# First adaLN round in two column halves, with the first z tiles begun on half of the K chunks

## The chip, the cores and the metric

The kernel runs on one core of a Trainium2 chip. The metric is the time in microseconds (us) of one execution on the device, the median over runs. The engines are TensorE (PE in the profile, its weight loads PEld), VectorE (DVE), ScalarE (ACT), GpSimd (POOL) and SyncE (SP), which issues most of the transfers; the 16 DMA engines of the core serve all queues. Everything is float32 but for a few routing tables, and a float32 matmul is two rows of the PE in the trace.

## The reference

One decoder block on 512 tokens of width 1024. A conditioning vector c gives six modulation vectors; the first two, shift sh1 and scale sc1, act on the normed input. Then comes the projection z, a gated causal convolution beside a gated spatial unit, an output projection, and 32 experts of which each token uses two.

```python
c_act = jax.nn.silu(c)
mod = c_act @ w_ada[l] + b_ada[l]                       # 1024 -> 6 * 1024
sh1, sc1, gt1, sh2, sc2, gt2 = jnp.split(mod, N_MOD, axis=-1)
h = modulate(rms_norm(x, g_mix[l]), sh1, sc1)           # h * (1 + scale) + shift
z = h @ w_in[l]                                         # 1024 -> 2048
y_conv = conv_module(z[..., :1024], ...)                # a * sigmoid(g), 31 taps, layer norm, silu
y_sgu = chunked_sgu(z[..., 1024:], ...)
x = x + gt1 * (jnp.concatenate([y_conv, y_sgu], axis=-1) @ w_out[l])
h = modulate(rms_norm(x, g_ffn[l]), sh2, sc2)
x = x + gt2 * hier_moe(h, ...)
return rms_norm(x, g_final)
```

## The kernel before, in words

Each engine has its own instruction stream, written out by hand; semaphores order them. K, the width of 1024 that z sums over, is cut into KC = 8 chunks of 128.

**Loads.** SP issues in this order: x in four tiles of 512 KB; eight units of 1 MB of `w_ada` (round 0: unit n is K chunk n by the 2048 columns of sh1 and sc1); `win_a` and `win_g`, 2 MB each (the columns of `w_in` for the two halves of the convolution input); units 8 to 10, `win_v`, units 11 and 12, `win_u`, the rest. The units go through five buffers (`ada_buf`), so unit 5 waits until unit 0 is used (`ada_used`), and so on. ACT issues small constants (`consts_in`, L660).

**Round 0.** `ada(n)` on the PE multiplies the silu of c, repeated over 32 columns (`c_rep`), with unit n: four matmuls, one for each 512 columns, each in its own group of 32 columns of the array, all eight units added up in bank 4. Between the first four, x is turned (7 transposes a tile, L1228). DVE adds the bias (`mod_rows`, L845), the PE turns the row into columns (L1245), DVE makes `mod1_nat` and `a1_col` (L854, L858), and DVE and ACT scale and shift the eight chunks of `h_t` (L865, L648).

**z tiles.** `z_tile(n)`, 16 tiles of eight matmuls of 128x512 (L1270, L1267). Tiles 0 to 7 are pairs of a and g for the convolution, in banks 0 to 3: after tile 1 ACT takes the sigmoid of g (L671) and then scales units of round 1 (`ada_scale`, L665), DVE multiplies (`glu`, L871) and runs the 31 taps of the convolution, one instruction a tap (`conv`, L888). Each later `glu(i)` waits for sigmoid i and stands in DVE's stream behind taps: 18 of channel tile 0, `glu(1)`, 18 of tile 1, `glu(2)`, 16 of both, `glu(3)`, the last 10 of both, then `sgu_weights` (L936). On the PE, behind z tile 7, eight transposes of the spatial weights (L1322); behind z tile 8, row sums (L1335) that wait for `sgu_weights`. After the z tiles come the second part of the layer norm (L931 on DVE waits for `ln_spread_of`, L1305, on the PE), the output projection and the experts.

## Time and profile before

| | us |
|---|---|
| median of 3 runs | 529.69 (526.3 to 536.53) |
| the profiled execution, its time | 529.76 |
| its span in the trace | 528.0 |
| PE busy in it | 469.6 |
| DVE busy in it | 235.1 |

The span runs from the first to the last instruction in the trace; 1.8 us of the execution lie around it. The profiled execution is at the median. Times in the views are counted from the start of the span.

### The profile page before, as it was taken

What the parts mean: (1) busy time and instruction counts of PE and PEld (TensorE: products, weight loads), DVE (VectorE), ACT (ScalarE), POOL (GpSimd) and SP (SyncE); (2) the same over time, 40 slices, a digit from 0 to 9 for tenths busy, and PEclk for the clock granted to TensorE, in tenths of its full rate; (3) what the DMA queues carried; (4) which work ended last, traced back from release to release, by engine and by line L of the source; (5) the groups of instructions that cost most, each with busy time, mean ns of one, the idle gap of its engine ahead of it and who ended that gap; (6) DMA issues with size and microseconds to landing.
All of it is one profiled execution on the core that took longest, in us unless ns stands there. A gap on an engine that the chain in (4) does not pass through costs nothing.

```text
span 528.0 us, 7396 instructions
## 1 busy us (share of the span) xinstructions
PE 469.6 (89%) x2541; PEld 234.7 (44%) x2541; DVE 235.1 (45%) x485; ACT 190.1 (36%) x418; POOL 145.3 (28%) x129
## 2 busy tenths in 40 slices
PE   0859999899999999999899999269999999999893
PEld 0314444444434344564455555035555555555441
DVE  2130799999998442456412222102222222211127
ACT  6120433746331322335433444024444443334213
POOL 8100576699400000001323323102222222221100
PEclk9988999999999999998989999779999999999998
DMA  8999954558408990015699999998999999999666
GB/s 323 422 392 388 385 209 144 163 202 306 172 0 337 421 423 15 40 79 200 220 367 379 367 379 394 399 413 321 379 369 389 376 381 393 385 391 418 265 218 274
DMA packets 35195, 159.70 MB, mean 302 GB/s; under 512 B 6836, under 2 KB 8372, under 8 KB 19774
## 3 DMA queue, kind: packets, MB, share of 16 engines
q1 hardware_dynamic: 25952, 147.33, 72.4%
q0 software_dynamic: 5408, 8.43, 4.8%
q10 hardware_dynamic: 3774, 3.14, 1.8%
q8 instruction: 35, 0.57, 0.4%
q14 instruction: 26, 0.21, 0.1%
HBM read 154.94 MB, written 12.85 MB: 318 GB/s over the span
## 4 chain that ended last, share of the span: by engine, by line
PE 74%; DMA 14%; DVE 6%; issue 2%; ACT 2%; SPq 1%; DVEq 0%; POOLq 0%
PE ps L1470 21%; PE ps L1270 16%; PE ps L1362 10%; PE ps L1482 9%; DMA ring<-in_w_up 6%; PE ps L1267 4%; PE ps L1462 3%; DMA ring<-in_w_in 3%; DMA ring<-in_w_ada 2%; PE ps L1403 2%; DVE ps L888 1%; PE ps L1383 1%; PE ps L1453 1%; PE ps L1476 1%; DMA ring<-y_rows 1%
## 5 line engine op out<-in xcount | busy, mean ns | idle before, releaser
L1470 PE MATMUL ps<-ring,work 128*64 128x256 f32 x928 | 116.1, 403 | 4.2 <-ACT work L777 2.6
L777 ACT ACTIVATE work<-ps,mod_col,a_col 128x64 f32<-128x64 f32 x256 | 79.4, 416 | 97.4 <-PE ps L1462 97.4
L1270 PE MATMUL ps<-ring 128*128 128x512 f32 x192 | 86.7, 612 | 2.8 <-DMA ring<-in_w_in 2.8
L1470 PEld LDWEIGHTS ps<-ring,work 128*64 128x64 f32 x928 | 66.2, 139 | 42.5 <-issue 5.5
L888 DVE SCALAR_TENSOR_TENSOR ps<-ring,conv_c,ps 128x512 f32<-128x512 f32 x116 | 80.7, 750 | 1.2
L529 POOL TENSOR_TENSOR ring<-ring 128x2048 f32<-128x2048 f32 x14 | 64.3, 4596 | 57.0 <-ACT ring L665 55.7
L566 POOL DMA_INDIRECT y_rows<-work x32 | 33.4, 1043 | 141.6 <-DVE work L1102 136.0
L1093 DVE TENSOR_TENSOR work<-work,ps 128x128 f32<-128x128 f32 x32 | 9.3, 289 | 124.0 <-ACT work L783 124.0
L1482 PE MATMUL ps<-ring,work 128*64 128x512 f32 x256 | 60.4, 592 | 0.8 <-DVE work L1097 0.8
L1270 PEld LDWEIGHTS ps<-ring 128*128 128x128 f32 x192 | 37.2, 196 | 51.3 <-issue 46.3
L1362 PE MATMUL ps<-work 128*128 128x512 f32 x128 | 57.3, 598 | 0.5 <-DVE work L982 0.5
L558 POOL DMA_INDIRECT work<-xn_rows,work x32 | 30.5, 953 | 36.0 <-DVE work L1089 19.6
L1102 DVE TENSOR_TENSOR work<-ps,work 128x512 f32<-128x512 f32 x33 | 22.9, 693 | 36.8 <-PE ps L1482 36.8
L1362 PEld LDWEIGHTS ps<-work 128*128 128x128 f32 x128 | 23.5, 190 | 30.4 <-issue 27.4
L665 ACT ACTIVATE ring<-ring,c_col 128x2048 f32<-128x2048 f32 x16 | 31.3, 1996 | 8.4 <-DMA ring<-in_w_ada 8.4
L1462 PE MATMUL ps<-ident,work 64*128 64x64 f32 x256 | 23.4, 234 | 8.0 <-DMA work<-xn_rows,work 7.6
L1482 PEld LDWEIGHTS ps<-ring,work 128*64 128x64 f32 x256 | 18.5, 135 | 24.3 <-issue 18.1
L1267 PE MATMUL ps<-ring 128*128 128x512 f32 x64 | 28.2, 595 | 0.0
L548 POOL CAST work<-tok_id 128x128 f16<-128x128 f32 x1 | 0.3, 326 | 100.2 <-PE ps L1362 100.2
L783 ACT ACTIVATE work<-ps 128x128 f32<-128x128 f32 x32 | 8.9, 279 | 48.5 <-PE ps L1470 48.5
L1210 PE MATMUL ps<-ring 128*32 128x512 f32 x64 | 9.9, 706 | 17.7 <-DMA ring<-in_w_ada 17.7
L1083 DVE TENSOR_TENSOR work<-slot_iota,work 128x512 f16<-128x512 f32 x32 | 22.0, 691 | 4.7 <-issue 2.3
(214 smaller groups left out, 400.6 us busy)
## 6 DMA issues: line engine op xcount, KB each, us to landing
ring<-in_w_down SPq DMA_DIRECT2D x32, 1024.0 KB, 19.7
ring<-in_w_gate SPq DMA_DIRECT2D x28, 1024.0 KB, 18.2
ring<-in_w_up SPq DMA_DIRECT2D x28, 1024.0 KB, 20.5
ring<-in_w_ada SPq DMA_DIRECT2D x24, 1024.0 KB, 9.6
ring<-in_w_in SPq DMA_DIRECT2D x4, 2048.0 KB, 20.1
work<-in_w_out SPq DMA_DIRECT2D x1, 4096.0 KB, 15.8
work<-in_w_gate SPq DMA_DIRECT2D x4, 1024.0 KB
work<-in_w_up SPq DMA_DIRECT2D x4, 1024.0 KB
```

The source lines that it names most:

```text
L529: pool.tensor_tensor(total, total, ada_buf(ADA_BUF[n]), ALU.add).then_inc(ada_used, 1)
L558: pool.indirect_dma_start(tokens_at(b).rearrange("p k n -> p (k n)"), None, xn_rows, bass.IndirectOffsetOnAxis(row_idx[0:SLOTS, r, 0:1], 0 ...
L566: pool.indirect_dma_start(y_rows, bass.IndirectOffsetOnAxis(row_idx[:, r, 1:2], 0), y_exp[:, b], None, bounds_check=4 * S - 1, oob_is_err= ...
L665: act.activation(ada_buf(b), ada_buf(b), ACT.Copy, scale=c_col[:, k:k + 1]).then_inc(ada_scaled, 1)
L777: last = act.activation(dst[:, k, :], ps[:, bank, k * SLOTS:(k + 1) * SLOTS], ACT.Identity, bias=mod_col[:, 0, k:k + 1], scale=a2_col[:, k ...
L888: ins = dve.scalar_tensor_tensor(y_cat[:, i, :] if k == TAPS - 1 else ps[:, 4 + i % 2, :], y_pad[:, i, k:k + S], conv_c[:, i, k:k + 1], ps ...
L1267: last = pe.matmul(ps[:, bank, :], h_t[:, k, part], w[:, k, :], start=(k == 0), stop=(k == KC - 1))
L1270: last = pe.matmul(ps[:, bank, :], w[:, k, part], h_t[:, k, :], start=(k == 0), stop=(k == KC - 1))
L1362: last = pe.matmul(ps[:, bank, :], y_cat[:, m, t * P:(t + 1) * P], wout_sb[:, m, h * HALF:(h + 1) * HALF], start=(m == CT), stop=(m == CT ...
L1462: last = pe.transpose(ps[:, bank, k * SLOTS:(k + 1) * SLOTS], tokens_at(b)[:, k, :], ident[part, part])
L1470: last = pe.matmul(ps[SLOTS * j:SLOTS * (j + 1), bank, 0:2 * P].rearrange("p (g f) -> p g f", g=2), src[:, k, :], w[:, :, k, j, :], start= ...
L1482: last = pe.matmul(ps[SLOTS * j:SLOTS * (j + 1), bank, :], src[:, f * SLOTS:(f + 1) * SLOTS], w[:, f, j * HALF:(j + 1) * HALF], start=(f = ...
```

## The change

Round 0 is cut in two halves of 512 columns of sh1 and the same 512 of sc1. A unit of round 0 is now two K chunks by one half, still 1 MB, brought by two transfers of 512 KB, so units 0 to 3 hold half 0 and units 4 to 7 half 1. The four matmuls of a unit go to four column groups by (chunk of the two, shift or scale), so that each sum stands in two groups; half 0 goes to bank 4, half 1 to bank 6. The bias is added by two matmuls with one row each at the end of a half, DVE only copies the row out, and `turn_mod0` turns it and adds the two groups with eight matmuls against two columns of the identity. A half gives four K chunks of `h_t`.

`win_a` and `win_g` are loaded in two halves of four K chunks, the first ones after unit 3, the second ones after unit 7. The PE turns all of x first. Then the z tiles 0 to 3 are done in parts (`z_part`), the PE doing units 4 to 7 between them. The constants that ACT issued ahead of the first sigmoid (`load_consts`) are issued behind it and behind the three scalings that follow.

The core of the diff (empty lines and renumbered waits on `mod_rows_ready` left out):

```diff
--- before.py
+++ after.py
@@ -372,2 +372,6 @@
+        def ada_landed(n):
+            return sum(32 if m < KC else 16 for m in range(n + 1) if ADA_BUF[m] == ADA_BUF[n])
         def load_expert(eng, e):
@@ -400,6 +404,16 @@
                 r, k = n // KC, n % KC
+                if not r:
+                    half, k = n // T, 2 * (n % T)
+                    unit = ada_buf(b).rearrange("p (k v m) -> p k v m", k=2, v=2)
+                    for v in range(2):
+                        at = v * D + half * HALF
+                        sp.dma_start(unit[:, :, v], ada_v[:, k:k + 2, at:at + HALF]).then_inc(ada_in[b], 16)
+                    return
                 sp.dma_start(ada_buf(b), ada_v[:, k, r * ROUND:(r + 1) * ROUND]).then_inc(ada_in[b], 16)
-            for n in range(KC):
-                ada_unit(n)
+            def win_half(q, dst, first, late):
+                ks = slice(KC // 2 * late, KC // 2 * late + KC // 2)
+                sp.dma_start(dst[:, ks], win_dram[:, ks, first:first + CW]).then_inc((win_late if late else win_in)[q], 16)
             def win_block(q, dst, first):
@@ -407,4 +421,7 @@
-            win_block(0, win_a, 0)
-            win_block(1, win_g, CW)
+            for late in range(2):
+                for n in range(T * late, T * late + T):
+                    ada_unit(n)
+                win_half(0, win_a, 0, late)
+                win_half(1, win_g, CW, late)
             for n in range(KC, KC + 3):
@@ -638,3 +655,3 @@
-                act.wait_ge(mod_rows_ready, r + 1)
+                act.wait_ge(mod_rows_ready, r + 2)
                 for q, v in pairs:
@@ -644,5 +661,5 @@
-            act.wait_ge(a1_ready, 1)
             act.wait_ge(xnt_ready_act, KC // 2)
             for k in range(1, KC, 2):
+                act.wait_ge(a1_ready, 2 * k // KC + 1)
                 act.activation(h_t[:, k, :], h_t[:, k, :], ACT.Identity, bias=mod1_nat[:, 0, k:k + 1],
@@ -651,3 +668,4 @@
-            for dst, src in (
+            def load_consts():
+              for dst, src in (
                 (w_sgu_raw, sgu_w[0].rearrange("h t s -> t h s")),
@@ -658,3 +676,3 @@
                 (b_router[:, G:NR], b_fine.rearrange("l g e -> l (g e)").to_broadcast([P, NE])),
-            ):
+              ):
                 act.dma_start(dst, src).then_inc(consts_in, 16)
@@ -663,3 +681,3 @@
                 k, b = n % KC, ADA_BUF[n]
-                act.wait_ge(ada_in[b], 16 * ADA_BUF[:n + 1].count(b))
+                act.wait_ge(ada_in[b], ada_landed(n))
                 act.activation(ada_buf(b), ada_buf(b), ACT.Copy, scale=c_col[:, k:k + 1]).then_inc(ada_scaled, 1)
@@ -673,2 +691,4 @@
                     ada_scale(n)
+                if i == 0:
+                    load_consts()
             for par in range(2):
@@ -840,6 +860,3 @@
-                if r:
-                    dve.wait_ge(ada_summed, r)
-                else:
-                    dve.wait_ge(ada_used, KC)
+                dve.wait_ge(ada_summed, r)
                 dve.tensor_tensor(rows, ps[:, bank, :], bada_sb[:, r, :], ALU.add).then_inc(mod_rows_ready, 1)
@@ -848,3 +865,23 @@
             dve.wait_ge(xn_turned, 2)
-            mod_rows(0, mod0, 4)
+            def mod0_rows(h):
+                dve.wait_ge(ada_used, T * (h + 1))
+                dve.tensor_copy(mod0[h], ps[:, 4 + 2 * h, :]).then_inc(mod_rows_ready, 1)
+            def mod0_cols(h):
+                dve.wait_ge(conv_c_turned, 2 + h)
+                link(dve.tensor_copy(mod1_nat[:, :, T * h:T * h + T],
+                                     ps[:, 5, 0:2 * T].rearrange("p (j v) -> p v j", j=T)))
+                dve.wait_ge(conv_c_ready, 1)
+                dve.scalar_tensor_tensor(a1_col[:, T * h:T * h + T], mod1_nat[:, 1, T * h:T * h + T], 1.0,
+                                         conv_c[:, :, TAPS + 5 + h], ALU.add, ALU.mult).then_inc(a1_ready, 1)
+                dve.wait_ge(a1_ready, h + 1)
+                dve.wait_ge(xnt_ready_dve, KC // 2)
+                for k in range(T * h, T * h + T, 2):
+                    dve.tensor_scalar(h_t[:, k, :], h_t[:, k, :], a1_col[:, k:k + 1], mod1_nat[:, 0, k:k + 1],
+                                      ALU.mult, ALU.add).then_inc(h_dve, 1)
+            mod0_rows(0)
             dve.wait_ge(conv_c_turned, 1)
@@ -852,16 +889,5 @@
                             ).then_inc(conv_c_ready, 1)
-            dve.wait_ge(mod0_turned, 1)
-            link(dve.tensor_copy(mod1_nat[:].rearrange("p v (h j) -> p (v h) j", h=2),
-                                 ps[:, 5, :].rearrange("p (j q m) -> p q j m", j=4, q=4)[:, :, :, 0]))
-            dve.wait_ge(conv_c_ready, 1)
-            dve.scalar_tensor_tensor(a1_col[:].rearrange("p (h j) -> p h j", h=2),
-                                     mod1_nat[:, 1, :].rearrange("p (h j) -> p h j", h=2), 1.0,
-                                     conv_c[:, :, TAPS + 5:TAPS + 7].rearrange("p j h -> p h j"),
-                                     ALU.add, ALU.mult).then_inc(a1_ready, 1)
-            dve.wait_ge(a1_ready, 1)
-            dve.wait_ge(xnt_ready_dve, KC // 2)
-            for k in range(0, KC, 2):
-                dve.tensor_scalar(h_t[:, k, :], h_t[:, k, :], a1_col[:, k:k + 1], mod1_nat[:, 0, k:k + 1],
-                                  ALU.mult, ALU.add).then_inc(h_dve, 1)
+            mod0_cols(0)
+            mod0_rows(1)
+            mod0_cols(1)
             dve.wait_ge(pool_consts, 1)
@@ -1205,11 +1231,32 @@
             pe.wait_ge(norm_ready, 1)
-            def ada(n, bank):
+            def ada(n):
-                pe.wait_ge(ada_in[ADA_BUF[n]], 16 * ADA_BUF[:n + 1].count(ADA_BUF[n]))
-                for q in range(4):
-                    last = pe.matmul(ps[32 * q:32 * q + 32, bank, :], c_rep[:, n, :],
-                                     ada_buf(ADA_BUF[n])[:, q * HALF:(q + 1) * HALF],
-                                     start=(n == 0), stop=(n == KC - 1))
+                pe.wait_ge(ada_in[ADA_BUF[n]], ada_landed(n))
+                half = n // T
+                for i in range(2):
+                    k = 2 * (n % T) + i
+                    for v in range(2):
+                        at = 32 * (2 * i + v)
+                        last = pe.matmul(ps[at:at + 32, 4 + 2 * half, :], c_rep[:, k, :],
+                                         ada_buf(ADA_BUF[n])[:, (2 * i + v) * HALF:(2 * i + v + 1) * HALF],
+                                         start=(k < 2), stop=(k == KC - 1), skip_group_check=True)
+                if n % T == T - 1:
+                    pe.wait_ge(bada_in, 64)
+                    pe.wait_ge(pool_consts, 1)
+                    for v in range(2):
+                        q = 32 * (2 * v + half)
+                        last = pe.matmul(ps[32 * v:32 * v + 32, 4 + 2 * half, :], ones[q:q + 1, 0:32], bada_sb[q:q + 1, 0, :],
+                                         start=False, stop=True, skip_group_check=True)
                 last.then_inc(ada_used, 1)
+            def turn_mod0(h):
+                pe.wait_ge(mod_rows_ready, h + 1)
+                if h:
+                    pe.wait_ge(a1_ready, 1)
+                for j in range(4):
+                    for i in range(2):
+                        last = pe.matmul(ps[:, 5, 2 * j:2 * j + 2], mod0[h][:, j * P:(j + 1) * P],
+                                         ident[:, 64 * i:64 * i + 64:32], start=(i == 0), stop=(i == 1), skip_group_check=True)
+                last.then_inc(conv_c_turned, 1)
             def ada_total(r, bank):
@@ -1224,3 +1271,2 @@
             for t in range(T):
-                ada(t, 4)
                 pe.wait_ge(xn_ready, t + 1)
@@ -1233,4 +1279,4 @@
             last.then_inc(xn_turned, 1)
-            for n in range(T, KC):
-                ada(n, 4)
+            for n in range(T):
+                ada(n)
             pe.wait_ge(rows_in, 16 * 7)
@@ -1242,6 +1288,30 @@
             last.then_inc(conv_c_turned, 1)
-            pe.wait_ge(mod_rows_ready, 1)
-            for j in range(4):
-                last = pe.transpose(ps[:, 5, j * P:(j + 1) * P], mod0[:, j * P:(j + 1) * P], ident[:])
-            last.then_inc(mod0_turned, 1)
+            turn_mod0(0)
+            def z_part(n, ks):
+                q, w, cols = n % 2, (win_a, win_g)[n % 2], n // 2
+                pe.wait_ge((win_late if ks[0] >= KC // 2 else win_in)[q], 16)
+                for k in ks:
+                    if n == 0:
+                        pe.wait_ge(h_act if k % 2 else h_dve, k // 2 + 1)
+                    last = pe.matmul(ps[:, n, :], w[:, k, cols * P:(cols + 1) * P], h_t[:, k, :],
+                                     start=(k == 0), stop=(k == KC - 1))
+                if ks[-1] == KC - 1:
+                    last.then_inc(z_done, 1)
+            early, late = range(0, KC // 2), range(KC // 2, KC)
+            z_part(0, early)
+            ada(4)
+            z_part(1, early)
+            for n in range(5, KC):
+                ada(n)
+            z_part(2, range(0, 2))
+            turn_mod0(1)
+            z_part(2, range(2, KC // 2))
+            z_part(0, late)
+            z_part(1, late)
+            z_part(3, early)
+            z_part(2, late)
+            z_part(3, late)
@@ -1262,4 +1332,2 @@
                 for k in range(KC):
-                    if n == 0:
-                        pe.wait_ge(h_act if k % 2 else h_dve, k // 2 + 1)
                     part = slice(cols * P, (cols + 1) * P)
@@ -1307,3 +1375,3 @@
-            for n in range(4 * CT):
+            for n in range(4, 4 * CT):
                 z_tile(n)```

The PE's instructions from its first transpose to the end of z tile 7. L1210 is `ada` before and L1240 after; L1248 the bias; L1240 before and L1286 after the turn of the convolution's constants; L1245 before and L1258 after the turn of the modulation row; L1270 and L1298, L1338 the z tiles. The kernel before:

```order
L1210 MATMUL ps<-ring 32x512 x4
L1228 MATMUL ps<-ident,work 128x128 x7
...
L1232 MATMUL ps<-ident,work 128x128 x4
L1210 MATMUL ps<-ring 32x512 x16
L1240 MATMUL ps<-ident,work 128x38 x4
L1245 MATMUL ps<-ident,work 128x128 x4
L1270 MATMUL ps<-ring 128x512 x64
L1322 MATMUL ps<-ident,work 128x128 x8
L1267 MATMUL ps<-ring 128x512 x8
L1335 MATMUL ps<-ring,ones 64x128 x8
```

The same stretch of the PE in the changed kernel:

```order
L1278 MATMUL ps<-ident,work 128x128 x4
L1240 MATMUL ps<-ring 32x512 x16
L1248 MATMUL ps<-ring,ones 32x512 x2
L1286 MATMUL ps<-ident,work 128x38 x4
L1258 MATMUL ps<-ident,work 128x2 x8
L1298 MATMUL ps<-ring 128x512 x4
L1240 MATMUL ps<-ring 32x512 x4
L1298 MATMUL ps<-ring 128x512 x4
L1240 MATMUL ps<-ring 32x512 x12
L1248 MATMUL ps<-ring,ones 32x512 x2
L1298 MATMUL ps<-ring 128x512 x2
L1258 MATMUL ps<-ident,work 128x2 x8
```

All matmuls of units 0 to 7 stood ahead of the first z matmul; now those of units 4 to 7, a bias and a turn stand among the first ten z matmuls, and a row of 22 z matmuls (L1298) and one of 32 (L1338) follow.

ACT's instructions from the copies of turned x (L635 before, L652 after) to the second sigmoid (L671 before, L689 after). The kernel before:

```order
L635 COPY ring<-ps 128x512 x4
L648 ACTIVATE ring<-ring,mod_nat,a_col 128x512 x4
L660 DMA work<-in_sgu_w 128x8x128
L660 DMA gffn_col<-in_g_ffn 128x8
...
L660 DMA b_router<-in_b_fine 128x32
L671 ACT_TABLE_LOAD
L671 ACTIVATE work<-ps 128x512
L665 ACTIVATE ring<-ring,c_col 128x2048 x3
L671 ACTIVATE work<-ps 128x512
```

The same stretch of ACT in the changed kernel:

```order
L652 COPY ring<-ps 128x512 x4
L665 ACTIVATE ring<-ring,mod_nat,a_col 128x512 x4
L689 ACT_TABLE_LOAD
L689 ACTIVATE work<-ps 128x512
L683 ACTIVATE ring<-ring,c_col 128x2048 x3
L678 DMA work<-in_sgu_w 128x8x128
L678 DMA gffn_col<-in_g_ffn 128x8
...
L678 DMA b_router<-in_b_fine 128x32
L689 ACTIVATE work<-ps 128x512
```

The six issues moved from ahead of the first sigmoid to between the first and the second.

## Rows read from the trace of the kernel before

**Rows 1.** The chain that ended last (start us, us, what), pieces of it.

```profile
2.67 12.02 DMA ring<-in_w_ada
...
22.47 14.98 DMA ring<-in_w_in
37.50 58.28 PE ps L1270 x128
...
96.44 0.69 DVE ring L871
...
216.88 1.71 PE ps L1383 x16
```

**Rows 2.** PE in order of time, until the first z tiles.

```profile
14.83 1.93 PE L1210 MATMUL ps<-ring 128*32 128x512 f32 x8 [14.83 <-DMA ring<-in_w_ada]
...
29.58 1.06 PE L1210 MATMUL ps<-ring 128*32 128x512 f32 x8 [1.42 <-DMA ring<-in_w_ada]
32.08 1.06 PE L1210 MATMUL ps<-ring 128*32 128x512 f32 x8 [1.44 <-DMA ring<-in_w_ada]
...
34.06 0.66 PE L1245 MATMUL ps<-ident,work 128*128 128x128 f32 x4 [0.55 <-DVE work L845]
37.50 23.08 PE L1270 MATMUL ps<-ring 128*128 128x512 f32 x46 [2.78 <-DMA ring<-in_w_in]
```

**Rows 3.** DVE in order of time, between the last unit and z tile 0.

```profile
33.32 0.69 DVE L845 TENSOR_TENSOR work<-ps,ring 128x512 f32<-128x512 f32 x1 [5.93 <-PE ps L1210]
...
34.76 0.17 DVE L854 COPY mod_nat<-ps 128x16 f32<-128x16 f32 x1 [0.53 <-PE ps L1245]
34.97 0.17 DVE L858 SCALAR_TENSOR_TENSOR a_col<-mod_nat,conv_c 128x8 f32<-128x8 f32 x1
35.17 1.91 DVE L865 TENSOR_SCALAR ring<-ring,a_col,mod_nat 128x512 f32<-128x512 f32 x4
```

**Rows 4.** Stretches: length; PE, PEld, DVE, ACT, POOL busy; PE clock; DMA share; GB/s.

```profile
14.00:17.00 3.00, 2.17 (x10) 0.55 (x11) 0.40 (x1) 0.00 (x0) 0.84 (x4) 1.00 1.01 421
...
33.00:37.50 4.50, 1.17 (x13) 0.74 (x9) 3.17 (x8) 2.33 (x4) 0.00 (x0) 0.93 1.05 387
...
60.00:80.00 20.00, 20.00 (x48) 8.92 (x47) 19.11 (x27) 5.26 (x4) 17.09 (x4) 1.00 0.72 256
```

**Rows 5.** Stretches of PE alone: length, PE busy, PE clock, DMA share, GB/s.

```profile
28.00:35.00 7.00, 3.32 (x28) 1.00 1.04 385
...
36.50:37.00 0.50, 0.00 (x0) 0.89 1.07 393
...
43.50:44.00 0.50, 0.50 (x2) 0.79 1.03 417
...
262.00:263.00 1.00, 0.74 (x9) 0.58 0.90 336
```

**Rows 6.** ACT and its queue in order of time.

```profile
35.18 0.40 ACTq L660 DMA_DIRECT2D work<-in_sgu_w  x1
...
48.82 1.28 ACT L671 ACT_TABLE_LOAD   x1 [10.72 <-issue]
54.60 0.60 ACT L671 ACTIVATE work<-ps 128x512 f32<-128x512 f32 x1 [4.50 <-PE ps L1270]
55.10 5.78 ACT L665 ACTIVATE ring<-ring,c_col 128x2048 f32<-128x2048 f32 x3
```

**Rows 7.** DVE in order of time, from the first glu to the end of the convolution.

```profile
55.30 0.69 DVE L871 TENSOR_TENSOR ring<-ps,work 128x512 f32<-128x512 f32 x1 [18.22 <-ACT work L671]
...
70.21 0.68 DVE L871 TENSOR_TENSOR ring<-ps,work 128x512 f32<-128x512 f32 x1
...
103.63 1.28 DVE L936 TENSOR_TENSOR ring<-ps,work 128x512 f32<-128x512 f32 x2
...
164.17 0.69 DVE L931 TENSOR_TENSOR work<-ring,ps 128x512 f32<-128x512 f32 x1 [2.16 <-PE ps L1305]
```

**Rows 8.** PE in order of time, behind z tile 7.

```profile
95.61 1.04 PE L1322 MATMUL ps<-ident,work 128*128 128x128 f32 x8
96.48 7.03 PE L1267 MATMUL ps<-ring 128*128 128x512 f32 x16
104.96 1.09 PE L1335 MATMUL ps<-ring,ones 128*64 128x128 f32 x16 [1.45 <-DVE ring L936]
```

More of the change, by code:

```diff
@@ L156, in build_block @@
         tri = work[:, 6944:7072]
-        mod0 = work[:, 0:HALF]
+        mod0 = [work[:, h * HALF:(h + 1) * HALF] for h in range(2)]
         mod1 = ring_at(4 * SLOT_W + 10400, HALF)
@@ L231, in build_block @@
         win_in = [sem(f"win_in_{n}") for n in "aguv"]
+        win_late = [sem(f"win_late_{n}") for n in "ag"]
         sgu_rows_in = sem("sgu_rows_in")
@@ L249, in build_block @@
         xnt_ready_act = sem("xnt_ready_act")
-        mod0_turned = sem("mod0_turned")
         ada_used = sem("ada_used")
@@ L424, in _ @@
             sp.wait_ge(ada_used, ROUNDS * KC)
-            sp.wait_ge(mod_rows_ready, ROUNDS)
+            sp.wait_ge(mod_rows_ready, ROUNDS + 1)
             load_expert(sp, 0)
@@ L1242, in _ @@
             last.then_inc(conv_c_turned, 1)
-            pe.wait_ge(mod_rows_ready, 1)
-            for j in range(4):
-                last = pe.transpose(ps[:, 5, j * P:(j + 1) * P], mod0[:, j * P:(j + 1) * P], ident[:])
-            last.then_inc(mod0_turned, 1)
+            turn_mod0(0)
[23 more added lines that the diff above has]
+            z_part(3, late)
             def z_tile(n):
                 bank = n % 4 if n < 2 * CT else n % 2
-                if 4 <= n < 2 * CT + 2:
+                if n < 2 * CT + 2:
                     old = n - 4
@@ L1276, in ln_centre @@
                 if pair:
-                    pe.wait_ge(mod_rows_ready, 3)
+                    pe.wait_ge(mod_rows_ready, ROUNDS + 1)
                 else:
@@ L1302, in ln_spread_of @@
                 if pair and j:
-                    pe.wait_ge(mod_rows_ready, 3)
+                    pe.wait_ge(mod_rows_ready, ROUNDS + 1)
                 part = slice(32 * j, 32 * j + 32)
@@ L1325, in _ @@
                     if n == 11:
-                        pe.wait_ge(mod_rows_ready, 2)
+                        pe.wait_ge(mod_rows_ready, ROUNDS)
                     else:
```

## The prediction

> **What bounds the kernel now.** I read the chain that ended last first [rows 1]: until 37.5 us it is loads, `w_ada` until 14.69 and `win_a` until 37.45; then 58.28 us of z matmuls without a gap; then at 96.44 it passes to DVE. The order of time of DVE [rows 7] says how near DVE is to that chain: it waits 18.22 us for the first sigmoid and starts at 55.30, and from there it has no wait worth a tenth of a microsecond until 164.17, where it waits 2.16 us for the PE; the second glu, at 70.21, shows no wait at all. So two engines run side by side from 55.3 on. They meet twice: the PE's row sums wait 1.45 us for DVE's `sgu_weights` [rows 8], and DVE waits for the PE at 162 us [rows 7]. Between these two points the PE runs through, so what moves the end is first **when DVE starts** (the end of z tile 1), then the PE's pace behind 104.96. That z tile 3 or 7 ends sooner is worth nothing by itself, since the PE then waits longer for `sgu_weights`.
>
> **The loads.** A unit of 1.05 MB takes 2.49 us at 421 GB/s, with pieces of 8 KB, and 2.71 us at 387 GB/s, with the pieces of 2 KB of `win_a` [rows 4]. The rule holds for the kernel before: unit 7 at 14.69 + 7 x 2.49 = 32.1 (it is used at 32.08 [rows 2]), `win_a` two of 2.71 later, 37.5. Now all pieces are of 2 KB. From unit 0 at 14.7 (kept) at 2.71 each: unit 3 at 22.8, first half of `win_a` 25.5, of `win_g` 28.2, units 4 to 7 at 30.9, 33.7, 36.4, 39.1, second halves 41.8 and 44.5. Later SP issues are not held: buffers 0 to 2 are free from about 24 us on, well ahead of their landing.
>
> **Half 0 to z.** Unit 3: matmuls 1.06 [rows 2] to 23.9. The bias: two column groups, at most as long as the unit's four, 1.06, to 24.9. DVE copies 0.69 to 25.6. The turn: eight matmuls with 128x128 weights and two columns; the nearest row has 36 columns, 16 instructions in 1.71 [rows 1], the four transposes before took 0.66 [rows 2]; I take 1.71, to 27.4. Then 0.17 + 0.17 + 0.54, a step of L865's four, and gaps [rows 3]: z starts at 28.4, where it started at 37.50. The turn of x and its copies are hidden: they are done while unit 0 lands.
>
> **To the end of z tile 1.** A z tile is 16 instructions in 6.90 us at the full clock (the 58.28 less 3.1 of half clock, below, by eight), 0.86 a matmul. Four matmuls to 31.8; unit 4 to 32.9; four to 36.3; unit 5 to 37.4, unit 6 to 38.5; unit 7 lands 39.1, to 40.2; bias 41.2; two matmuls 42.9; turn 44.6 (DVE's copy lies under the two); two matmuls 46.3; four of tile 0 to 49.8 and four of tile 1 to 53.2, with chunks 4 to 7 of `h_t` ready since about 45.5. The sigmoid follows 0.4 later, 53.6 against 54.60 [rows 6]: **1.0 us sooner**. The nine microseconds at the start are spent on four matmuls of z tile 2 ahead of it (3.4), units 4 to 7 (4.2), a bias and a turn (2.8), and a short wait.
>
> That is with the PE at 2.4 GHz. Before, the granted clock fell to half at 36.9, behind 2.2 us without work, and rose at 43.7 [rows 5]; 6.2 us of z ran at half and paid 3.1 us for it. Whether the new start is at half clock no row decides: with 3.32 of 7 us busy the clock stood [rows 5], but it fell at 262 with no pause above 1.3 us. If it is at half, 3.1 us come on top, of which 0.6 fill the wait for unit 7: 1.5 us later than before. I take the middle, **0.2**, and keep both ends, -1.0 and +1.5.
>
> **The gap behind z tile 8.** DVE is ready with `sgu_weights` 50.3 us after the first sigmoid (54.60 to 104.92 [rows 6, 7]), as before. The PE has, between the end of tile 1 and the row sums, 12 matmuls now where it had 16: four of tile 2 are already done. 3.44 us less, so its wait of 1.45 [rows 8] becomes **4.9 us**, wherever tile 1 ends. All that the early z matmuls gained beyond DVE's start is lost here, and the pause has a price of its own: the clock fell after 2.2 us of nothing at 34.7 [rows 5], so it should fall in this pause too. From the fall until the return at 43.7 it was 6.8 us, 6.2 of them with work, costing 3.1. If it falls 2.2 us into the pause, 4.1 of the 6.8 meet work, 2.0. Between 2.0 and 3.1 I take **2.5 us**. Behind 104.96 the PE sets the end (DVE waits for it at 164.17), so this passes through whole. Lower end 0, if the clock stands.
>
> The Trainium skill, in "TensorE: Matmul & The Clock Gate", section HAM oscillation, says the same of pauses: a PE that stands idle for the length of a DMA wait is throttled again and does its next tile cold. By that rule this pause costs; without it the sum of this part is 0. The fall at 36.9 agrees with it, the fall at 262 shows that it is not all.
>
> **The rest.** The constants move behind sigmoid 0 and three scalings: ACT is held by their issue, from 35.18 to 48.8, 13.6 us, when the queues were full [rows 6]. Now: sigmoid at 54.6, scalings to 60.9, then the issues; sigmoid 1 must be done by 70.2 for glu(1) [rows 7], so they may take 8.7 us. By then SP's backlog is nearly through (the rate falls to 256 GB/s from 60 us on [rows 4]), so I take 6 us and a cost of **0**; 13.6 would cost 4.9. What follows in the layer norm, projection and experts holds no load that waits for an absolute time, so it shifts as a whole.
>
> **Sum** against the profiled 529.76, which is at the median of the runs: 0.2 + 2.5 + 0 = 2.7, so **532.5**. With the ends of the terms, 528.8 to 534.4. A measurement of this kernel tells about 2% (10.6 us) from no change; its three runs lie from 526.3 to 536.5.
>
> **Rivals.** *Faster: transfers share less.* Unit 0 landed at 14.69 though x and it, 3.15 MB, need only about 8 us at 387 to 421 GB/s behind the issue at 2.67: some 4 us of transfers issued behind it were served first. If transfers of half the size share less, every landing is up to 4 us sooner, and with it unit 7, the end of tile 1 and DVE's start; with the clock kept in the pause the kernel gains 5, 525. For it: the wait for unit 7 is on the path. Against: `win_a`, of other pieces, was as late as the rule says. Chance 0.25, clock kept with no such gain (528.8) included.
>
> *Slower: ACT's queue.* Place: between sigmoid 0 and 1. If the six issues take more than 8.7 us, glu(1) is late, DVE stands, and all behind follows; the PE's pause grows by the same. At 13.6 us it is 4.9 + 2.7, 537. For it: one of the six alone took 5.4 us there, in a full queue; against: the queue then drains. Chance 0.2.
>
> *Slower: halved transfers move slower.* If 512 KB pieces do not keep the queue full and the rate falls to the 256 GB/s of the partly empty queue [rows 4], a unit takes 4.1 us, unit 7 lands at 51.6, 12.5 later, and the time is near 543 (10.6 of the 12.5 and 2.7 with what the PE can still do in between). The x loads have that size and the stretches behind them are full, so chance 0.05. "DMA: Bandwidth & Descriptors" of the Trainium skill, section Bandwidth, speaks for this rival: transfers should be batched to 1 MiB or more for three quarters of the peak.
>
> **How the numbers follow.** The forecast, from 529 to 534.4, has 0.5; the faster rival 0.25 (525 to 529), the ACT queue 0.2 (534 to 538), the slow transfers 0.05 (543). The range takes in all but the last and a little of the faster one: 525 to 538. Faster by over 2% (below 519.1) needs more than any case holds, 0.03; slower by over 2% (above 540.3) is the last case and a little of the ACT one, 0.06; within 2%, 0.91.
>
> **What would show it.** The first z matmul at about 28 us; sigmoid 0 at 53.6 to 55.9; a pause of the PE of about 5 us ahead of the row sums, ended by DVE's `sgu_weights`, and a granted clock of 0.5 behind it; DVE with no wait at glu(1). I am wrong if sigmoid 0 comes before 51 (loads sooner), if DVE waits at glu(1) (ACT), or if the clock stands in the pause.

## The result and the profile after

| | before | after |
|---|---|---|
| median of 4 runs, us | 529.27 (526.3 to 536.53) | 535.77 (533.21 to 537.7) |
| profiled execution, us | 529.76 | 537.23 |
| its span, us | 528.0 | 535.5 |

The ratio after to before is 1.0104 with a 95% interval of 1.0062 to 1.0147: the change costs 3.3 to 7.8 us, 5.5 at the middle. (The two medians of the table lie 6.5 apart.) The forecast was 532.5 us within 525 to 538. The way and the range hold; the loss is twice the forecast's 2.7 us.

The start of the PE, in order of time (answers to [rows 2]). L1274 and L1278 turn x, L1240 are the units, L1248 the bias, L1258 the turn of the modulation row, L1298 the z tiles in parts.

```profile
16.76 1.92 PE L1240 MATMUL ps<-ring 128*32 128x512 f32 x16
20.24 1.06 PE L1240 MATMUL ps<-ring 128*32 128x512 f32 x8 [1.56 <-DMA ring<-in_w_ada]
22.95 1.93 PE L1240 MATMUL ps<-ring 128*32 128x512 f32 x8 [1.65 <-DMA ring<-in_w_ada]
24.82 1.92 PE L1248 MATMUL ps<-ring,ones 1*32 1x512 f32 x4
26.67 0.64 PE L1286 MATMUL ps<-ident,work 38*128 38x38 f32 x4
27.63 3.57 PE L1258 MATMUL ps<-ident,work 128*128 128x2 f32 x16 [0.32 <-DVE work L870]
32.34 5.42 PE L1298 MATMUL ps<-ring 128*128 128x512 f32 x8 [1.13 <-DVE ring L883]
...
42.32 2.78 PE L1240 MATMUL ps<-ring 128*32 128x512 f32 x24
45.03 1.05 PE L1248 MATMUL ps<-ring,ones 1*32 1x512 f32 x4
46.01 1.98 PE L1298 MATMUL ps<-ring 128*128 128x512 f32 x4
47.83 1.84 PE L1258 MATMUL ps<-ident,work 128*128 128x2 f32 x16
...
108.56 1.97 PE L1403 MATMUL ps<-ring,ones 128*64 128x128 f32 x16 [4.68 <-DVE ring L962]
```

The loads came as forecast: unit 3 at 22.95 (22.8 forecast), and units 5 to 7 were all there when the PE came to them. But the same instructions take about twice as long in half 0 as in half 1: the last unit 1.93 against 1.06 for an undisturbed one, the bias 1.92 against 1.05, the turn 3.57 against 1.84. The granted clock says why (stretches of PE alone: length, PE busy, clock, DMA share, GB/s; answers to [rows 5]):

```profile
21.00:22.00 1.00, 0.31 (x4) 1.00 1.06 387
22.00:23.00 1.00, 0.04 (x4) 0.61 1.06 389
...
35.00:36.00 1.00, 1.00 (x3) 0.56 1.10 395
36.00:37.00 1.00, 1.00 (x4) 1.00 1.00 373
...
106.00:107.00 1.00, 0.00 (x0) 1.00 1.02 434
107.00:108.00 1.00, 0.00 (x0) 0.78 0.36 148
...
114.00:115.00 1.00, 1.00 (x3) 0.81 0.57 98
```

It fell at 22.2, in the wait for unit 3, and came back at 35.9. A granted clock of 0.50 is 1.2 GHz and one of 1.00 is 2.4 GHz, and that factor of two accounts for nearly all of the difference. The second fall, at 107.6, is in the pause ahead of the row sums, and lasts to 114.4. DVE and ACT, in order of time (answers to [rows 6, 7]):

```profile
58.40 0.60 ACT L689 ACTIVATE work<-ps 128x512 f32<-128x512 f32 x1 [5.47 <-PE ps L1298]
58.41 0.41 ACTq L678 DMA_DIRECT2D work<-in_sgu_w  x1
...
64.49 0.88 ACTq L678 DMA_DIRECT2D b_router<-in_b_fine  x1
68.70 0.60 ACT L689 ACTIVATE work<-ps 128x512 f32<-128x512 f32 x1 [4.03 <-PE ps L1298]
```

```profile
59.10 0.69 DVE L897 TENSOR_TENSOR ring<-ps,work 128x512 f32<-128x512 f32 x1 [7.98 <-ACT work L689]
...
74.01 0.68 DVE L897 TENSOR_TENSOR ring<-ps,work 128x512 f32<-128x512 f32 x1
...
107.22 1.28 DVE L962 TENSOR_TENSOR ring<-ps,work 128x512 f32<-128x512 f32 x2
...
170.57 0.69 DVE L957 TENSOR_TENSOR work<-ring,ps 128x512 f32<-128x512 f32 x1 [2.96 <-PE ps L1373]
```

The first z matmul starts 5.2 us sooner than before, and yet DVE starts 3.8 us later, 59.10 against 55.30. At `sgu_weights` the delay is 3.6. At the second layer-norm product it is 6.4, 170.57 against 164.17: the pause and its half clock added 2.8. At the end of the span it is 7.5. The profiled execution is one of the two longer ones of four (537.23 and 537.7 against 534.31 and 533.21), so these steps add up to more than the 5.5 of the ratio.

### The profile page after: what moved, and what is told of

It reads as the page before. It is cut to its first block, busy times and chain, and to the rows that moved or that the text cites. A ratio compares the mean times of both kernels' runs of the same rounds, so it can differ in the third digit from the quotient of the medians.

```text
span 535.5 us, 7487 instructions
## 1 busy us (share of the span) xinstructions
PE 478.0 (89%) x2577; PEld 241.8 (45%) x2577; DVE 236.2 (44%) x488; ACT 190.0 (35%) x418; POOL 145.6 (27%) x129
## 4 chain that ended last, share of the span: by engine, by line
PE 67%; DVE 14%; DMA 11%; SPq 3%; issue 2%; ACT 2%; DVEq 0%; POOLq 0%
PE ps L1538 21%; PE ps L1430 10%; PE ps L1550 9%; DVE ps L914 8%; DMA ring<-in_w_up 6%; PE ps L1338 5%; PE ps L1335 4%; PE ps L1298 4%; PE ps L1530 3%; DMA ring<-in_w_ada 2%; SPq L411 2%; PE ps L1471 2%; PE ps L1451 1%; PE ps L1521 1%; DMA ring<-y_rows 1%
## 5 line engine op out<-in xcount | busy, mean ns | idle before, releaser
L1338 PE MATMUL ps<-ring 128*128 128x512 f32 x128 | 56.1, 594 | 0.0
L575 POOL DMA_INDIRECT work<-xn_rows,work x32 | 30.6, 955 | 36.0 <-issue 18.5
L1128 DVE TENSOR_TENSOR work<-ps,work 128x512 f32<-128x512 f32 x33 | 22.8, 692 | 36.8 <-PE ps L1550 36.8
L1338 PEld LDWEIGHTS ps<-ring 128*128 128x128 f32 x128 | 24.1, 190 | 31.5 <-issue 30.0
L1430 PEld LDWEIGHTS ps<-work 128*128 128x128 f32 x128 | 23.5, 190 | 30.4 <-issue 27.4
L683 ACT ACTIVATE ring<-ring,c_col 128x2048 f32<-128x2048 f32 x16 | 31.2, 1994 | 3.1 <-DMA ring<-in_w_ada 3.1
L1298 PE MATMUL ps<-ring 128*128 128x512 f32 x64 | 30.2, 627 | 1.1 <-DVE ring L883 1.1
L1335 PE MATMUL ps<-ring 128*128 128x512 f32 x64 | 30.1, 628 | 0.0
## 6 DMA issues: line engine op xcount, KB each, us to landing
ring<-in_w_in SPq DMA_DIRECT2D x4, 1024.0 KB, 13.6
```

The source lines that it names most:

```text
L683: act.activation(ada_buf(b), ada_buf(b), ACT.Copy, scale=c_col[:, k:k + 1]).then_inc(ada_scaled, 1)
L1298: last = pe.matmul(ps[:, n, :], w[:, k, cols * P:(cols + 1) * P], h_t[:, k, :], start=(k == 0), stop=(k == KC - 1))
L1335: last = pe.matmul(ps[:, bank, :], h_t[:, k, part], w[:, k, :], start=(k == 0), stop=(k == KC - 1))
L1338: last = pe.matmul(ps[:, bank, :], w[:, k, part], h_t[:, k, :], start=(k == 0), stop=(k == KC - 1))
L1430: last = pe.matmul(ps[:, bank, :], y_cat[:, m, t * P:(t + 1) * P], wout_sb[:, m, h * HALF:(h + 1) * HALF], start=(m == CT), stop=(m == CT ...
```

## The experiments

All are read in the same way: sigmoid 0 (when DVE can start), the second layer-norm product of pair 0 (DVE's last wait for the PE), both from the profile of one execution, and the ratio to the kernel before over all executions on the same chip. That ratio is estimated with its interval and is not exactly the quotient of two medians. The median of the kernel before was 529.27 on the first chip, 529.90 beside e1 to e4, 528.93 beside e5 to e8 and 529.58 beside e9 to e12. e1 to e4 and e8 had 6 executions, e7 11, the others 12. *Fill* is a matmul of the identity with a part of x into a bank that nobody reads; it leaves the output as it is.

| kernel | sigmoid 0 | LN product | median us | ratio to before, 95% |
|---|---|---|---|---|
| before | 54.60 | 164.17 | 529.27 | |
| after | 58.40 | 170.57 | 535.77 | 1.0104 (1.0062 to 1.0147) |
| e8, after again | 55.98 | 166.85 | 535.21 | 1.0125 (1.0088 to 1.0161) |
| e1, fill behind units | 57.19 | 169.28 | 534.88 | 1.0094 (1.0063 to 1.0126) |
| e2, x between units | 60.60 | 171.37 | 536.78 | 1.0135 (1.0104 to 1.0165) |
| e3, fill in the pause | 55.81 | 165.17 | 535.00 | 1.0090 (1.0056 to 1.0124) |
| e4, constants early | 62.03 | 173.89 | 541.04 | 1.0188 (1.0145 to 1.0231) |
| e5, fill everywhere | 56.74 | 166.10 | 531.22 | 1.0046 (1.0019 to 1.0073) |
| e6, before with fill | 51.68 | 161.24 | 528.09 | 0.9998 (0.9971 to 1.0025) |
| e7, tile 2 behind | 57.07 | 166.63 | 533.68 | 1.0066 (1.0033 to 1.0099) |
| e9, e5 with transposes | 52.11 | 161.48 | 527.79 | 0.9971 (0.9941 to 1.0001) |
| e10, e5 with bias first | 55.43 | 164.80 | 532.71 | 1.0051 (1.0020 to 1.0083) |
| e11, e9, bias, order | 53.06 | 162.42 | 529.86 | 1.0008 (0.9978 to 1.0038) |
| e12, no fill | 51.76 | 162.76 | 530.20 | 1.0018 (0.9993 to 1.0044) |

### First four: one suspect each

Theory: the half clock costs, ahead of z and in the pause. Rival: the loads, or DVE's late start alone. e1 puts fill behind units 0 to 2:

```diff
             for n in range(T):
                 ada(n)
+                if n == 0:
+                    pe.wait_ge(xnt_ready_act, 3)
+                if n < T - 1:
+                    fill((HALF, HALF // 2), 6)
```

> The changed kernel with matmuls on constant data, 512 and 256 columns, behind units 0, 1 and 2 of round 0, whose sums nobody reads; they keep the PE at work while the next unit lands. Theory (the clock): in the changed kernel the PE worked under half of the time between 17 and 22.6 us, so the granted clock fell at 22.6, and unit 3, the bias, the turn and the first z matmuls ran at half. With the filler the clock stays at 1.0, the first z matmul starts at about 28.5 instead of 32.3, sigmoid 0 at about 53.5 instead of 58.4, and the kernel takes 4 to 5 us less than the changed one: about 531, 1 to 2 us more than before. Rival (the loads): transfers in pieces of 2 KB set the end of z tile 1; then sigmoid 0 stays past 56 and the time gains under 2 us.

The clock now held through the units but fell at 27.7, during the turn, so the first z matmul came at 31.30 and sigmoid 0 at 57.19. My place for the fall was incomplete: filling the waits moves it, and does not remove it. (The fill also held unit 3 back by 1.2 us.) The numbers are those of the rival, sigmoid 0 past 56 and a gain under 2 us (the ratio is 1.0094 against 1.0104), but not for its reason: the wait ahead of the first z matmul, 1.13 us, ended with DVE's scaling of `h_t` and not with a load.

e2 undoes "x turned first":

```diff
             for t in range(T):
+                ada(t)
                 pe.wait_ge(xn_ready, t + 1)
...
             last.then_inc(xn_turned, 1)
-            for n in range(T):
-                ada(n)
```

> The changed kernel with one part undone: units 0 to 3 stand again each ahead of the transposes of one tile of x, as before the change. Theory (the clock): the PE has work from 14.8 us on with shorter pauses, so the clock falls later or not at all in front of z, and turn of x first is what costs: sigmoid 0 at 53.5 to 56, 2 to 4 us gained on the changed kernel. Rival: the order is worth nothing, since the last thing to land is unit 3 at 22.9 either way and the pauses between units are as long; then the clock still falls before z and the time stays within 1 us of the changed kernel.

The theory failed: sigmoid 0 came at 60.60, later and not sooner. The rival had the clock right, but saw no cost in the order. The transposes now stood in the chain (the convolution's constants waited for the copies of x until 28.70) and the clock fell at 28.4 and stayed down to 38.7. In the traces turning x first is the better order; the time does not tell it apart from the changed kernel.

e3 puts five fills of 512 columns ahead of the row sums:

```diff
                 if n == 8:
+                    pe.wait_ge(sig_ready, 3)
+                    fill((HALF,) * 5, 1)
                     pe.wait_ge(sgu_w_ready, 2)
```

> The changed kernel with five matmuls of 512 columns on constant data between z tile 8 and the row sums, in the pause of 4.7 us, whose sums nobody reads. Theory (the pause costs a clock fall): the granted clock stays at 1.0 from 104 to 115 and the kernel gains 2.9 us on the changed one. Rival (DVE alone sets the end from its late start, and the PE catches up behind the pause): gain under 1 us.

The stretch behind the pause, e3 (length; PE, PEld, DVE, ACT, POOL busy; clock; DMA share; GB/s):

```profile
104.00:108.00 4.00, 3.61 (x23) 1.77 (x22) 4.00 (x8) 2.00 (x1) 3.86 (x2) 1.00 0.43 115
108.00:112.00 4.00, 4.00 (x11) 1.85 (x10) 4.00 (x7) 0.00 (x0) 3.86 (x2) 1.00 0.58 231
```

and the changed kernel:

```profile
104.00:108.00 4.00, 0.00 (x0) 0.00 (x0) 4.00 (x8) 2.39 (x2) 3.88 (x4) 0.94 0.78 262
108.00:112.00 4.00, 3.44 (x18) 2.41 (x19) 4.00 (x7) 2.00 (x1) 3.86 (x2) 0.50 0.45 135
```

The clock stands, and from sigmoid 0 to the layer-norm product it takes 109.36 us against 112.17 in the changed kernel and 110.87 in e8: the pause costs 1.5 to 2.8 us, shown in the trace. The ratio, 1.0090, lies within the interval of the changed kernel: over six executions the gain was too small to tell, and the 2.9 us of the theory are not shown in the time.

e4 issues the constants ahead of the first sigmoid again:

```diff
+            load_consts()
+
             def ada_scale(n):
...
-                if i == 0:
-                    load_consts()
```

> The changed kernel with the six constant loads of ACT issued ahead of the first sigmoid again. Theory: their place costs nothing in the changed kernel, since the issue took 7 us beside ACT's scalings and sigmoid 1 came 4.7 us before it was needed; the time stays within 1 us. Rival: the small transfers, now beside the loads of the z weights, slow those loads again and sigmoid 0 comes up to 1.5 us later.

Both theories failed, and by much. ACT in order of time:

```profile
49.82 0.41 ACTq L678 DMA_DIRECT2D work<-in_sgu_w  x1
...
59.37 1.34 ACTq L678 DMA_DIRECT2D b_router<-in_b_fine  x1
60.74 1.28 ACT L691 ACT_TABLE_LOAD   x1 [9.41 <-issue]
62.03 0.60 ACT L691 ACTIVATE work<-ps 128x512 f32<-128x512 f32 x1
```

The sigmoid, and even its table load, stand behind six issues that take 10.9 us in a full queue. Before the change they began at 35.18, right behind one early `a1_ready`; now half 1 is ready only at 49.8, so the old place would block sigmoid 0 by some 3.6 us (62.03 against 58.40). That the change moved `load_consts` is worth some 4 us to it (1.0188 against 1.0104).

### Second four: the chain and the order

e5 keeps e3's fill, puts 512 and 128 columns behind each of units 0 to 2, and closes the chain:

```diff
             last.then_inc(conv_c_turned, 1)
+            fill((P,), 6)
             turn_mod0(0)
+            fill((HALF,), 6)
```

> The changed kernel with matmuls on constant data wherever the PE was found short of work: 512 and 128 columns behind units 0, 1 and 2, 128 ahead of the turn of half 0, 512 behind it, and five of 512 ahead of the row sums; nobody reads their sums. Theory, as it now stands (the clock falls because the bias rows, the turn with two columns and the waits around them, 5 us ahead of the first z matmul, count as little work): the clock now stays at 1.0 up to z, z starts near 28.5, sigmoid 0 comes at 53 to 54, the row sums run at the full clock, and the kernel takes 4 to 6 us less than the changed one on this chip: level with before or 1 us under it. Rival (the turn's own many small instructions bring the fall whatever stands around them): the clock falls between 26 and 30 again, sigmoid 0 at 55.5 or later, gain 3 us at most, from the pause.

The PE of e5 in order of time has no wait between 16 and 31 us:

```profile
24.46 1.05 PE L1248 MATMUL ps<-ring,ones 1*32 1x512 f32 x4
25.44 0.44 PE L1295 MATMUL ps<-ident,work 38*128 38x38 f32 x4
25.81 0.49 PE L1265 MATMUL ps<-x_sb,ident 128*128 128x128 f32 x2
26.41 2.93 PE L1258 MATMUL ps<-ident,work 128*128 128x2 f32 x16
29.20 2.06 PE L1265 MATMUL ps<-x_sb,ident 128*128 128x512 f32 x2
31.04 5.06 PE L1309 MATMUL ps<-ring 128*128 128x512 f32 x8
```

and its clock fell all the same, at 27.2, in the middle of the two-column matmuls, so the rival was right on the clock in this execution. The ratio to before fell from 1.0125 (e8, same chip) to 1.0046, 4 us, the theory's lower end. The profile does not show these 4 us: e5's profiled execution took 534.83 us and is one of three near 535 among twelve, the other nine took 529.6 to 532.1 with a higher mean clock (0.969 to 0.973 against 0.961), while e8's is the shortest of its six. Whether the clock fell ahead of z in the nine is not known.

e6 gives the kernel before its fill in the wait for `win_a`:

```diff
             last.then_inc(mod0_turned, 1)
+            fill((HALF,) * 3, 4)
```

> The kernel before with three matmuls of 512 columns on constant data behind the turn of the modulation row, in the wait of 2.8 us for win_a; nobody reads their sums. Theory (the end follows DVE's start, and 3.1 us of it were half clock): the granted clock stays at 1.0, z starts at 37.5 as before, sigmoid 0 comes at 51.5 instead of 54.6, and the kernel takes 3 us less than before, 0.994 of it. Rival (something later takes the gain back, the pause ahead of the row sums for one, since the PE's distance to DVE does not change): under 1 us.

In the profile all of it came: z at 37.64 with the clock at 1.00 from 37 to 44, where it stood at 0.52; sigmoid 0 at 51.68, the layer-norm product 2.93 sooner, the span 524.4 against 528.0. Over 12 executions the median was 528.09 against 528.93, ratio 0.9998 (0.9971 to 1.0025). That excludes the theory's 0.994 and fits the rival's gain under 1 us. The step from the clock to DVE's start and to the layer-norm product is shown in one execution; that the 3 us reach the time is refuted for the mean. Whether something later takes them back, or the kernel before often starts z at the full clock anyway, stays open.

e7 takes tile 2's early matmuls out of the way of tile 1, and leaves one fill of the five ahead of the row sums (this part not shown). Against e5:

```diff
-            z_part(2, range(0, 2))
+            fill((HALF,), 7)
             turn_mod0(1)
-            z_part(2, range(2, KC // 2))
             z_part(0, late)
             z_part(1, late)
+            z_part(2, early)
             z_part(3, early)
```

> As the kernel with filler everywhere, but tile 2's early matmuls stand behind tiles 0 and 1 and no longer ahead of the end of tile 1, one filler of 512 columns takes their place while DVE copies the row of half 1, and one (not five) stands ahead of the row sums, whose pause should be 1.5 to 2.5 us again. Theory (DVE's start sets the end, so 3.4 us of z matmuls of tile 2 ahead of it are a pure delay): sigmoid 0 comes 1.5 to 2.5 us sooner than with filler alone, and so does the end. Rival (the wait for unit 7 and for the late halves of the weights, which land at 39 to 44.5, takes the place of the moved matmuls): under 0.7 us.

Sigmoid 0 came at 57.07, no sooner than e5's 56.74. The place of the four matmuls was taken by a wait of 1.13 us for `h_t` at 48.39 and a fall of the clock from 48.1 to 51.5, behind the second turn. The rival had the size, but not the cause: the wait was for `h_t`, not for a load. The idea that tile 2 is a pure delay is not borne out; the clock undid it.

> The changed kernel itself once more, on the chip of the three above, so that their differences can be read on one chip. Both theories: 535 to 536 us, sigmoid 0 at 55.8 to 58.4 by where the clock falls between 22.6 and 28 us, and the clock at half behind the pause ahead of the row sums.

e8 has the first fall at 27.4, not at 22.2, and sigmoid 0 at 55.98, in the same code as 58.40. Where the clock falls differs between executions by 5 us, and with it DVE's start by 2.4.

### Last four: what the chain is made of

e9 turns the row as before the change, by four transposes, and lets DVE add the groups (DVE's two lines not shown); the rest is e5:

```diff
-                for j in range(4):
-                    for i in range(2):
-                        last = pe.matmul(ps[:, 5, 2 * j:2 * j + 2], mod0[h][:, j * P:(j + 1) * P],
-                                         ident[:, 64 * i:64 * i + 64:32], ...)
+                for j in range(4):
+                    last = pe.transpose(ps[:, 5, j * P:(j + 1) * P], mod0[h][:, j * P:(j + 1) * P], ident[:])
```

> The kernel with filler in the whole chain of half 0 and in the pause, in which the turn of each half is done by four transposes of 128x128 instead of eight two-column matmuls (16 instructions), and DVE adds the two column groups. Theory (the two-column matmuls bring the fall of the clock: with the PE at work all the time it still fell at 27.4, in the middle of them): the clock stays at 1.0 ahead of z, the turn takes 0.7 instead of 1.8 to 3, sigmoid 0 comes at 53 to 53.5 instead of 56.7, and the time falls by about 3 us to the level of before. Rival (the fall comes from the bias rows ahead of the turn or from the filler itself): the clock falls between 26 and 30 all the same, sigmoid 0 at 55 or later, gain 1.5 us at most.

Stretches of the PE alone (length, PE busy, clock, DMA share, GB/s), e5:

```profile
24.00:26.00 2.00, 2.00 (x17) 1.00 1.07 391
26.00:28.00 2.00, 1.89 (x13) 0.79 1.04 383
28.00:30.00 2.00, 2.00 (x8) 0.50 1.06 388
30.00:32.00 2.00, 2.00 (x4) 0.50 1.05 387
```

and e9:

```profile
24.00:26.00 2.00, 2.00 (x17) 1.00 1.07 391
26.00:28.00 2.00, 1.85 (x8) 1.00 1.04 381
28.00:30.00 2.00, 1.57 (x4) 1.00 1.06 390
30.00:32.00 2.00, 2.00 (x5) 1.00 1.06 389
```

Up to 26.4 the two kernels do the same. e5 then has 16 instructions with two columns, and its clock falls; e9 has 4 transposes, is if anything less busy, and its clock stands. z starts at 28.43, sigmoid 0 comes at 52.11 (53 to 53.5 expected), and the ratio goes from 1.0046 to 0.9971, 4 us. Not all of that is the clock: the second turn, at the full clock in both, took 1.84 us in e5 and 0.60 in e9. These are single executions. Over twelve the mean granted clock of the whole span was 0.969 in e5 and 0.974 in e9.

e10 moves the bias ahead of the first unit of each half:

```diff
+                if n % T == 0:
+                    ... two bias matmuls, start=True
...
-                if n % T == T - 1:
-                    ... two bias matmuls, stop=True
```

> The kernel with filler in the whole chain of half 0 and in the pause, in which the two bias matmuls of a half stand ahead of its first unit instead of behind its last. Theory (two-column matmuls bring the fall): the clock falls near 27 all the same; the chain of each half is 1 us shorter, half 0's is mostly hidden under the load of win_a, half 1's counts, so sigmoid 0 comes 1 to 2 us sooner than 56.7. Rival (the bias rows bring the fall): the clock stays at 1.0 and sigmoid 0 comes at 52 to 53.

The clock fell at 29.3, so it falls without the bias rows ahead of the turn too. But it fell 1 us behind the two-column matmuls, which took 1.95 us, near the full clock's 1.84, and not in them as expected. Sigmoid 0 came 1.3 sooner than e5's, within the 1 to 2 expected. The time, 1.0051 against 1.0046, shows nothing of it. On the same chip as e9, with twelve executions each, the intervals do not overlap: 1.0020 to 1.0083 here, 0.9941 to 1.0001 there.

e11 takes both and puts one or two early matmuls of tile 2 between units 5 to 7:

```diff
             z_part(1, early)
-            for n in range(5, KC):
-                ada(n)
-            z_part(2, range(0, 2))
+            ada(5)
+            z_part(2, range(0, 1))
+            ada(6)
+            z_part(2, range(1, 2))
+            ada(7)
+            z_part(2, range(2, 3))
             turn_mod0(1)
-            z_part(2, range(2, KC // 2))
+            z_part(2, range(3, 4))
```

> Filler, transposes for the turn, the bias ahead of each half, and only as many early matmuls of tile 2 ahead of the turn of half 1 as fit in the waits for units 5 to 7. Theory (the end follows DVE's start, and what is left of the change's idea is the loads): z starts near 26.5, unit 7 lands at 39, sigmoid 0 comes at 50 to 51, 3.5 to 4.5 us sooner than before and 1 sooner than before with filler, and the kernel takes 3 to 4 us less than before. Rival (the clock falls in the many waits of this order, or the pause ahead of the row sums grows past its filler): 528 to 530, no gain on before.

The clock stood here too, so transposes with fill have it at 1.0 ahead of z in two kernels of two, the two-column turn with fill in none of three (e5, e7, e10), one profiled execution each. But sigmoid 0 was 53.06, not 50 to 51, and no better than e9: the PE never waited for units 5 to 7 and was late for all of them. A bias of 1.05 us and two early matmuls of tile 2, 1.1 each, now stood ahead of unit 7, where e9 still had a wait of 0.51 us for it. My estimate for e11 had the loads as the bound of this stretch; it was the PE's own work.

> The changed kernel without any filler, with transposes for the turn and the bias ahead of each half. Theory (the chain's own small matmuls are the cost ahead of z): the chain of half 0 is 2 us shorter and that of half 1 too, sigmoid 0 at 52 to 54.5 by the clock, the pause stays at 4.7 us with its fall, time 530 to 532. Rival (waiting for units, not the chain, brings the fall at 22 to 28): the clock still falls ahead of z and the time stays above 532.

e12 is e10's bias and e9's turn without fill (the two diffs above on the changed kernel). Sigmoid 0 came at 51.76 and the time at 1.0018, level with before and 1% under the changed kernel; the fall was still there, from 27.2 to 30.6, and cost 1.7 us (four z matmuls in 5.37 against 3.67) where it had cost 5.5. Theory and rival share this one: the time is the theory's, and a fall comes with waits and no two-column matmuls too.

No kernel here beats the one before beyond the interval. e9 comes nearest, 0.9971 (0.9941 to 1.0001).

## Why the prediction was right, and where its size was off

**What bounds the kernel: held up to the layer norm.** DVE's start sets the time up to there, and then the PE behind the row sums. Over the 13 profiled kernels the layer-norm product follows sigmoid 0 by 109.4 to 112.2 us. Behind it the end follows less closely: from the layer-norm product to the end of the span it took 363.8 us before, 364.9 after, 366.8 in e9 and 363.2 to 367.7 over all. e9 had its layer-norm product 2.7 us sooner than before and ended 0.3 later (528.3 against 528.0), and e6's 3 us do not show in its mean time. So a gain ahead of z is not simply passed through; why, stays open.

**The loads: held.** Unit 3 at 22.95 (22.8), spacing 2.71; the stretches from 17 to 35 us show 387 GB/s. Unit 7 shows in e9, where the PE waited for it until 39.09 (39.1). The rival of slower halved transfers falls with it: these transfers of 512 KB, queued behind each other, moved as fast as the 2 MB of `win_a` before. The trace does not follow, for such a queue, the rule of batching to 1 MiB or more that the prediction took from "DMA: Bandwidth & Descriptors" of the Trainium skill, section Bandwidth. Nor did they share less, so the faster rival fell too: it needed landings up to 4 us sooner, and units 3 and 7 came when forecast.

**The end of z tile 1: the term that was mis-sized.** The prediction took 0.2 us within -1.0 and +1.5; it was 3.8 in the profiled execution, 1.4 in e8. The step that failed is "if it is at half, 3.1 us come on top, of which 0.6 fill the wait". I put the half clock on the z matmuls alone, as in the kernel before. In the profiled execution of the changed kernel it began in the wait for unit 3 and lay on the chain too: 0.87 on unit 3, 0.87 on the bias, 0.2 on the constants, 1.73 on the turn and, with 3.6 for four matmuls in 5.42, 1.8 on z: 5.5, less the 0.6, makes the full-clock 53.6 into 58.5; measured 58.40. So the full-clock sum was right, and what was mis-sized is the half clock on the chain ahead of z: 5.5 us in place of 3.1. In e8, with the fall at 27.4, the end of tile 1 came 1.4 us later than before, inside the ends forecast. That the time stayed inside the range owes something to luck: the range was wide enough for a step that was 2.3 us outside its own bounds in the profiled execution.

**The turn: priced right at full clock, wrong in kind.** 1.71 from the 36-column row; 1.84 measured. What the row could not show is the clock around such a turn: with fill it fell in or just behind it in e5, e7 and e10 and stood with transposes in e9 and e11, one execution each.

**The pause: held.** 4.9 forecast, 4.68 measured, ended by `sgu_weights`; the clock fell in it, 2.5 us forecast, 2.8 and 1.5 measured in two executions.

**ACT's queue: held, cost 0**, though it worked otherwise: the issues ran beside the scalings, from 58.41 to 65.37, 7.0 us, and sigmoid 1 waited for the PE only. The reason given, a backlog nearly through at 256 GB/s, did not hold: from 58 to 65.4 us the rate was 366 GB/s. e4 shows how near this was.

**The rest: 1.1 us more than a rigid shift** in the profiled execution, 6.4 at the layer-norm product and 7.5 at the end, less than the 4.5 us by which that last stretch differs between the profiled executions; it stays open.

In the pause the PE had stood still for 3.7 us when the clock fell at 107.6, and the row sums ran at half clock, 1.97 us against 1.09 before. The trace agrees there with the rule of the Trainium skill in "TensorE: Matmul & The Clock Gate", section HAM oscillation, that the prediction weighed for the pause. The other falls are of another kind: at 22.2 the PE was 0.9 us into a wait of 1.65, and in e5 at 27.2 it had not waited since 16.65.

## What to carry to other kernels

Before splitting a stage so that its successor starts sooner, find which engine's start sets the end (here DVE behind tile 1), and count all that now stands ahead of that, not ahead of the first instruction of the next stage: z began 5.2 us sooner and DVE 3.8 later. Small matmuls in a dependent chain cost by their time, and in the executions profiled here also by a half clock around and behind them; four transposes a half, with the addition on DVE, gave back 4 us. Read a profile beside the spread of the times: one execution can be the longest or the shortest of its kernel. Where ACT or another computing engine issues loads, check what stands behind the issues at the new time, not at the old one.

## What the runs showed of the hardware

- In the one execution of each that was profiled, the granted clock fell at 27.2 in e5 with the PE at work without a wait, in 16 matmuls of two columns with 128x128 weights, and stood at 1.00 in e9, where four transposes took their place.
- The same kernel had its first fall at 22.2 in one execution and at 27.4 in another, which moved DVE's start by 2.4 us, and its executions took 532.6 to 537.7 us.
- The same six issues from ACT (one transfer of 512 KB, the others 128 KB or less) took 13.6 us in the kernel before, 10.9 in e4 and 7.0 in the changed kernel, while the DMA engines moved 396, 394 and 366 GB/s. Activations that stood ahead of them in ACT's stream ran beside them, but a table load and a sigmoid behind them waited (e4).
- Eight float32 matmuls with 128x128 weights and two columns took 1.84 us at the full clock, four transposes of 128x128 0.60 to 0.66 us.
- Transfers of 512 KB with pieces of 2 KB, queued behind each other, moved at 387 GB/s, as those of 2 MB with the same pieces did.
